# Differential attention on eight cores: score steps of one key tile instead of two

## The edit

A step now holds one key tile, and so two score banks. Even tiles use banks 0 and 1, odd tiles banks 2 and 3. The scores of a step wait for the exponential that last read their own pair of banks. The two buffers of exponentials keep their size and hold four steps, and the exponential of step n waits for the values of step n-4. The planner keeps a list of steps whose values are due, up to three; it puts a step's values as soon as its exponential is planned to be ready, or when the list is longer than three. It plans the filling up to a new target time and has new costs for a step.

```diff
--- before.py
+++ after.py
@@ -119,8 +119,7 @@
                             lo, hi = span_of(st, si, kt, h, j)
                             if lo < hi:
                                 tiles.append(KeyTile(st, si, kt, lo * 128, hi * 128, si == j))
-                        if tiles:
-                            unit.append(tiles)
+                        unit += [[t] for t in tiles]
                 for use, tiles in enumerate(unit):
                     mine.append(Step(no, j, h, tuple(tiles), not mine, False, len(loads), use))
                     no += 1
@@ -711,8 +710,8 @@
 
     def step_cost(self, s):
         n = max(t.hi - t.lo for t in s.tiles) / 2400.0
-        sc = 0.1 + n * (2 if s.h < EXACT else 1) + sum({"oth": 0.03, "own": 0.16}[t.st] for t in s.tiles if t.edge)
-        va = 0.12 + sum(2 * (t.hi - t.lo) / 128 * 0.03 for t in s.tiles)
+        sc = 0.07 + n * (2 if s.h < EXACT else 1) + sum({"oth": 0.03, "own": 0.16}[t.st] for t in s.tiles if t.edge)
+        va = 0.08 + sum(2 * (t.hi - t.lo) / 128 * 0.03 for t in s.tiles)
         ex = [0.2 + 2 * (t.hi - t.lo) / 1200.0 for t in s.tiles]
         return sc, va, ex
 
@@ -726,7 +725,7 @@
             ends.append(end - ex[1])
         ends.append(end)
         ready = end + 0.18
-        self.done["exp", s.no] = end + 0.18
+        self.done["exp", s.no] = self.on_bank[s.tiles[0].kt % 2] = end + 0.18
         self.done["p", s.no] = ready
 
     def landed(self, s, what):
@@ -736,6 +735,17 @@
         if what == "k":
             return max(self.done.get(("st", ("k", s.j, st, s.h // 2)), 1e9) for st in ("own", "oth")) + KV_LANDS
         return max(self.done.get(("st", ("v", s.j, st, tt)), 1e9) for st in ("own", "oth") for tt in range(4)) + KV_LANDS + 1.0
+
+    def bank_free(self, s):
+
+        return self.on_bank.get(s.tiles[0].kt % 2, 0.0)
+
+    def due(self, early):
+
+        if not self.pend or self.value_time(self.pend[0]) > self.t + early:
+            return False
+        self.values(self.pend.pop(0))
+        return True
 
     def value_time(self, s):
         at = max(self.done["p", s.no], self.landed(s, "v"))
@@ -857,7 +867,7 @@
         tw = {j: sum(weight_of(i) for i in tail(j)) for j in SLOTS}
         tw[LAST] -= sum(weight_of(i) for i in last_products())
         self.starts, self.head_ends = {}, 1e9
-        prev = None
+        self.pend, self.on_bank, self.lead_share = [], {}, 1.0
         for j in SLOTS:
             self.act_less = 0.0 if j < 3 else ACT_LESS
             self.starts[j] = self.t
@@ -887,51 +897,53 @@
                             self.t += 0.05
                     self.force = False
 
-                if prev is not None:
-                    while self.t + SLACK < max(self.done["exp", prev.no], self.landed(s, "k")):
-                        self.force = self.landed(s, "k") > 1e8
-                        if not self.urgent() and not self.fill():
-                            self.t += 0.05
-                    self.force = False
-                    self.t = max(self.t, self.done["exp", prev.no])
+                while self.t + SLACK < max(self.bank_free(s), self.landed(s, "k")):
+                    self.force = self.landed(s, "k") > 1e8
+                    if not self.urgent() and not self.due(0.0) and not self.fill():
+                        self.t += 0.05
+                self.force = False
+                self.t = max(self.t, self.bank_free(s))
                 k = next(n for n in range(i, len(self.steps[j])) if self.steps[j][n].last) - i
-                self.head_ends = self.t + 2.8 * (k + 1) if j < LAST else 1e9
+                self.head_ends = self.t + 1.42 * (k + 1) if j < LAST else 1e9
                 self.scores(s)
-                if prev is not None:
-                    while self.t + SLACK < self.value_time(prev):
-                        self.force = self.value_time(prev) > 1e8
+                self.pend.append(s)
+                while len(self.pend) > 3:
+                    while self.t + SLACK < self.value_time(self.pend[0]):
+                        self.force = self.value_time(self.pend[0]) > 1e8
                         if not self.urgent() and not self.fill():
                             if not self.force:
                                 break
                             self.t += 0.05
                     self.force = False
-                    self.values(prev)
-                prev = s
+                    self.values(self.pend.pop(0))
+                after = self.steps[j][i + 1] if i + 1 < len(self.steps[j]) else s
+                target = max(self.done["exp", s.no] - 0.75, self.bank_free(after) if after is not s else 0.0)
                 e += sum(self.step_cost(s)[2])
                 self.lead_share = 1.0 - (e / total_e) * 1.03 if j < LAST else 0.0
                 goal = total_g * e / total_e
                 while True:
-                    if self.urgent():
+                    if self.urgent() or self.due(0.05):
                         continue
                     behind = self.spent - spent0 < goal
-                    waiting = self.t + SLACK < self.done["exp", s.no]
+                    waiting = self.t + SLACK < target
                     if not behind and not waiting:
                         break
                     if not behind and self.spent - spent0 > goal + AHEAD_MAX:
                         break
-                    if behind and self.t > self.done["exp", s.no] + LATE_MAX and self.spent - spent0 > goal - BEHIND_MAX:
+                    if behind and self.t > target + LATE_MAX and self.spent - spent0 > goal - BEHIND_MAX:
                         break
                     if not self.fill():
-                        if self.t + 0.05 < self.done["exp", s.no] and (behind or waiting):
+                        if self.t + 0.05 < target and (behind or waiting):
                             self.t += 0.05
                             continue
                         break
             self.head_ends = 1e9
             self.drain(self.lead)
-        while self.t < self.value_time(prev):
-            if not self.urgent() and not self.fill():
-                self.t += 0.05
-        self.values(prev)
+        while self.pend:
+            while self.t < self.value_time(self.pend[0]):
+                if not self.urgent() and not self.fill():
+                    self.t += 0.05
+            self.values(self.pend.pop(0))
         self.attention_end = self.t
         self.act_less = -0.2
         self.attention = False
@@ -1305,7 +1317,7 @@
                 if s.use == 0:
                     e.wait_ge(S["vb", vk], N["vb", vk][s.load])
                 e.wait_ge(act, nACT["exp", s.no, s.tiles[-1].kt % 2])
-                vb, pt = vbufs[vk], PTs[s.no % 2]
+                vb, pt = vbufs[vk], PTs[s.no % 4 // 2][:, s.no % 2, :]
                 for c in range(2):
                     if s.first:
                         free(4 + c)
@@ -1313,7 +1325,7 @@
                     for i, (t, qb) in enumerate(blocks):
                         kv = (4 if t.st == "own" else 0) + t.kt
                         a0 = (4 + c) * 512 + qb * ACOL
-                        ins = e.matmul(ps[:, a0:a0 + VCOL], lhsT=pt[:, t.kt % 2, c * 512 + qb * 128:c * 512 + (qb + 1) * 128],
+                        ins = e.matmul(ps[:, a0:a0 + VCOL], lhsT=pt[:, c * 512 + qb * 128:c * 512 + (qb + 1) * 128],
                                        rhs=vb[:, kv, :], start=(s.first and i == 0), stop=(s.last and i == len(blocks) - 1))
                 ins.then_inc(pe, 1)
                 nPE.mark(("values", s.no))
@@ -1493,16 +1505,16 @@
                 nACT.mark("lam")
             elif kind == "S":
                 s = item[1]
-                pt = PTs[s.no % 2]
+                pt = PTs[s.no % 4 // 2][:, s.no % 2, :]
                 if s.no == 0:
                     e.wait_ge(S["const"], N["const"]["all"])
-                if s.no >= 2:
-                    e.wait_ge(pe, nPE["values", s.no - 2])
+                if s.no >= 4:
+                    e.wait_ge(pe, nPE["values", s.no - 4])
                 for t in s.tiles:
                     par = t.kt % 2
                     col = (((s.j - t.si) * 2 + (t.st == "own")) * 4 + t.kt) * HEADS + s.h
                     e.wait_ge(pe, nPE["scores", s.no, par])
-                    e.activation(out=pt[:, par, :].rearrange("p (c q) -> p c q", c=2)[:, :, t.lo:t.hi],
+                    e.activation(out=pt.rearrange("p (c q) -> p c q", c=2)[:, :, t.lo:t.hi],
                                  in_=ps[:, 2 * par * 512:(2 * par + 2) * 512].rearrange("p (c q) -> p c q", c=2)[:, :, t.lo:t.hi],
                                  func=AF.Exp, bias=bmt[:, col:col + 1], scale=1.0).then_inc(act, 1)
                     nACT.mark(("exp", s.no, par))
```

## What the kernel has to compute

```python
def hybrid_layer(x, mem, layer_idx, w_in, b_gate, pool_w, pool_scale, ...):
    proj = jnp.einsum('bsd,de->bse', x, w_in)          # widths 8 x 512 and 3 x 1024
    pool_u, pool_z, dq_, dk_, dv_, diff_z, mq_, mem_z, gates = parts
    ...
    # branch A: causal pooling, windows 2/4/8/16
    lam = exp(sum(lambda_q1 * lambda_k1)) - exp(sum(lambda_q2 * lambda_k2)) + lam_init
    q, k: (b, s, DIFF_HEADS, 2, DIFF_QK_DIM);  v: (b, s, DIFF_HEADS, DIFF_V_DIM)
    att = differential_attention(q, k, v, lam)         # branch B
    att = rms_norm(att, diff_norm_g) * (1.0 - lam_init)
    o_diff = att.reshape(b, s, BRANCH_WIDTH) * jax.nn.silu(diff_z)
    ...
    # branch C: attention to 256 memory tokens, 4 heads
    y = jnp.einsum('bsnc,ncd->bsnd', o, w_branch)
    g = jax.nn.sigmoid((gates + b_gate).reshape(b, s, N_BRANCH, d))
    merged = jnp.sum(g * y, axis=2)
    out = jnp.einsum('bsd,de->bse', merged, w_out)
    return layer_norm(DEEPNORM_ALPHA * x + out, ln_out_g, ln_out_b)

def differential_attention(q, k, v, lam):              # one block of 128 queries
    sc = jnp.einsum('bqhcd,bkhcd->bhcqk', q_blk, k) * scale
    dist = q_pos[:, None] - k_pos[None, :]
    bias = -slopes[:, None, None] * dist[None]
    sc = jnp.where((dist >= 0)[None, None, None], sc + bias[None, :, None], -jnp.inf)
    p = jax.nn.softmax(sc, axis=-1)
    a = p[:, :, 0] - lam * p[:, :, 1]
    return jnp.einsum('bhqk,bkhe->bqhe', a, v)
```

## Baseline

| | |
|---|---|
| time, median of 3 runs (lowest to highest) | 2538.53 us (2536.33 to 2540.99) |
| the profiled execution: its time | 2537.03 us |
| span of its slowest core (core 7); fastest core | 2535.5 us; 2525.7 us |
| mean granted TensorE clock, every core | 0.934 to 0.937 |
| TensorE matmul busy | 2164.4 us, 85% |
| TensorE weight load busy | 1084.0 us, 43% |
| ScalarE busy | 1737.3 us, 69% |
| VectorE busy | 1116.6 us, 44% |
| GpSimd busy | 502.3 us, 20% |
| chain that ended last | PE 68%, DVE 9%, issue 8%, ACT 5%, DMA 4%, POOL 3% |

### Profiler output for the unedited kernel

How to read it: one execution, slowest core, us unless ns; L and a number is a source line. 1 busy time by engine, 2 the same in 40 slices (tenths; PEclk the granted TensorE clock), 3 DMA queues, 4 the chain that set the end, 5 groups by cost and what they waited for, 6 DMA issues and landing times.

```text
span 2535.5 us, 66078 instructions; the slowest of 8 cores (2525.7 to 2535.5 us)
## 1 busy us (share of the span) xinstructions
PE 2164.4 (85%) x22232; PEld 1084.0 (43%) x22232; DVE 1116.6 (44%) x1851; ACT 1737.3 (69%) x2090; POOL 502.3 (20%) x436
## 2 busy tenths in 40 slices
PE   4675778799888997899978999989989988998974
PEld 2342344444444444444434444444444444444442
DVE  5263372732474236733275425355542264244204
ACT  2353575688667776677757677867788857878880
POOL 2131131322121112211122112122121121122102
PEclk9777889899999998899989999999999999999977
DMA  8687788887664456444644555455734553464440
GB/s 213 125 170 180 183 188 198 191 187 155 202 184 115 111 145 205 148 116 119 195 135 128 156 155 163 110 147 156 221 105 116 167 154 96 115 180 122 117 127 34
DMA packets 411563, 382.56 MB, mean 151 GB/s; under 512 B 251952, under 2 KB 318896, under 8 KB 405040
## 3 DMA queue, kind: packets, MB, share of 16 engines
q1 hardware_dynamic: 403824, 352.08, 49.3%
q0 software_dynamic: 7424, 26.25, 7.2%
HBM read 336.45 MB, written 83.76 MB: 166 GB/s over the span
## 4 chain that ended last, share of the span: by engine, by line
PE 68%; DVE 9%; issue 8%; ACT 5%; DMA 4%; POOL 3%; SPq 1%; DVEq 0%; ACTq 0%; POOLq 0%
PE ps L1243 41%; PE ps L1316 13%; PE ps L1284 9%; ACT sb_pt L1505 4%; PE ps L1295 1%; POOL sb_mvr L1913 1%; PE ps L1348 1%; DMA sb_kbuf<-ktd 1%; DMA ktd<-sb_sto 1%; PE ps L1338 1%; DVE sb_stt L1553 1%; DVE sb_fb L1823 1%; PE ps L1288 1%; DVE sb_stt L1555 1%; DMA sb_small<-small 1%
## 5 line engine op out<-in xcount | busy, mean ns | idle before, releaser
L1505 ACT ACTIVATE sb_pt<-ps,sb_small 128x1024 bf16<-128x1024 f32 (+3 forms) x1604 | 1461.0, 962 | 564.6 <-PE ps L1284 260.9
L1243 PE MATMUL ps<-sb_xTt,sb_wr 128*128 128x512 bf16 x2592 | 655.7, 386 | 48.3 <-DVE sb_rm L1758 12.1
L1316 PE MATMUL ps<-sb_vbuf,sb_pt 128*128 128x65 bf16 x10580 | 486.1, 198 | 43.6 <-DVE sb_maps L1623 28.7
L1316 PEld LDWEIGHTS ps<-sb_vbuf,sb_pt 128*128 128x128 bf16 x10580 | 391.3, 100 | 207.2 <-issue 203.4
L1284 PE MATMUL ps<-sb_QX,sb_kbuf 32*128 32x512 bf16 (+3 forms) x1600 | 290.7, 358 | 102.3 <-ACT sb_pt L1505 75.8
L1243 PEld LDWEIGHTS ps<-sb_xTt,sb_wr 128*128 128x128 bf16 x2592 | 228.3, 99 | 285.4 <-issue 88.9
L1284 PE MATMUL ps<-sb_QT,sb_kbuf 32*128 32x512 bf16 (+3 forms) x1608 | 290.5, 356 | 63.9 <-ACT sb_pt L1505 53.1
L1831 DVE SCALAR_TENSOR_TENSOR sb_fb<-sb_fb,ps 128x512 f32<-128x512 f32 x192 | 131.9, 687 | 345.0 <-PE ps L1243 258.1
L1913 POOL TENSOR_TENSOR sb_mvr<-sb_mvr,sb_expo 128x1 f32<-128x1 f32 x100 | 145.4, 1454 | 598.4 <-DVE sb_mvr L1561 593.2
L1243 PE MATMUL ps<-sb_xT,sb_wr 128*128 128x512 bf16 x768 | 200.8, 400 | 5.8 <-DVE sb_sto L1459 1.4
L1284 PEld LDWEIGHTS ps<-sb_QX,sb_kbuf 32*128 32x128 bf16 x1600 | 80.8, 91 | 268.8 <-issue 266.4
(11 more groups left out here) (127 smaller groups left out, 2176.2 us busy)
## 6 DMA issues: line engine op xcount, KB each, us to landing
sb_wr<-wbf_cb SPq DMA_DIRECT2D x412, 256.0 KB, 3.3
sb_kbuf<-ktd SPq DMA_DIRECT2D x218, 128.0 KB, 3.5
sb_vbuf<-vd SPq DMA_DIRECT2D x218, 128.0 KB, 4.4
sb_wbr<-wbf_br SPq DMA_DIRECT2D x64, 384.0 KB, 3.7
sb_row<-x_own SPq DMA_DIRECT2D x32, 512.0 KB, 6.3
hres<-sb_row SPq DMA_DIRECT2D x32, 512.0 KB, 5.7
sb_row<-x_oth SPq DMA_DIRECT2D x32, 512.0 KB, 5.9
sb_wv<-wbf_out SPq DMA_DIRECT2D x16, 1024.0 KB, 7.8
```

What stands on the lines that cost most here:

```text
L1243: ins = e.matmul(bank(k, n), lhsT=pairs[i][0], rhs=pairs[i][1], start=(i == 0), stop=(i == len(pairs) - 1))
L1316: ins = e.matmul(ps[:, a0:a0 + VCOL], lhsT=pt[:, t.kt % 2, c * 512 + qb * 128:c * 512 + (qb + 1) * 128], rhs=vb[:, kv, :], start=(s.first ...
L1505: e.activation(out=pt[:, par, :].rearrange("p (c q) -> p c q", c=2)[:, :, t.lo:t.hi], in_=ps[:, 2 * par * 512:(2 * par + 2) * 512].rearran ...
```

## Forecast, written ahead of the run

The prediction took TensorE to bound the attention stretch: about 140 us of added score time less 90 us of vanished waits gave a net +50 us, so about 2588 us, within 2525 to 2655.

## Timing with the edit

The kernel after takes 2717.70 us (median of 3 runs, 2711.98 to 2718.95) against 2538.53 us before (2536.33 to 2540.99). The ratio is 1.07, with a 95% interval of 1.0671 to 1.0728: slower.

A forecast was written before the change was run, and what follows sets the result against it.

The forecast's parts named there:

- TensorE bounds the attention stretch: From 300 to 2400 us TensorE was taken as the bound, busy for 1892 of 2100 us, ScalarE for 1555.
- Scores of one tile lose the side-by-side streaming of two tiles: Four score matmuls run side by side on four row groups, 0.33 to 0.40 us; one tile's two still hold 0.29.
- A pair costs 0.20 us more as two half steps, 140 us in all: On TensorE, two one-tile steps cost about 0.57 us where two tiles together cost 0.37; about 140 us more in sum.
- The narrower tiles and the distance terms add only 35 us: Some 560 tiles under 512 columns and the distance terms of three heads add perhaps 35 us on TensorE.
- 520 pairs of full width: 2090 matmuls 512 wide make 1045 tiles, about 520 pairs, hence 104 us more on TensorE.
- Waits worth 90 us disappear: Of 118 us that score matmuls wait for exponentials, perhaps 80 us goes, and some 10 us at the value matmuls.
- The range of 2525 to 2655 us: Whole kernel: 2588 us expected within this range; chances slower 0.78, faster by over 0.2% 0.17, within 0.2% 0.05.
- A mistimed plan: Rival from the follow-up runs: the planner prices a one-tile step too low; repricing would give 2600 us or less; no chance given.

## Afterwards

### Why the prediction was wrong

The main cause: with one key tile to a step, TensorE goes over from the full array to its 32-row groups 1537 times instead of 817, and each such visit with 512-column scores costs 0.42 to 0.43 us (0.10 to enter, 0.22 to stream, 0.10 to leave), whether it brings two score matmuls or four. Splitting the scores alone, in the kernel before with nothing else changed, made it 1.0727 times as long (1.0689 to 1.0765); the whole change made it 1.07 times as long (1.0671 to 1.0728).

- **TensorE bounds the attention stretch: right.** Added TensorE time came through to the end. On core 3 TensorE's busy time rose by 323 us (2159.8 to 2482.5), its idle time fell by 139, and the span rose by 184.
- **Scores of one tile lose the side-by-side streaming of two tiles: right in kind.** With one visit kept but the four matmuls on two row groups, the set took 0.54 us instead of 0.33, and the kernel 1.0405 times as long, 103 us.
- **A pair costs 0.20 us more as two half steps, 140 us in all: this is the step that failed.** It is 0.41 us for a pair of full width (2 x 0.417 instead of 0.425), and the busy time rose by 323 us. Three readings made it too small. A step of one tile was priced at 0.29 us from a row of the chain with two score matmuls. That row was a set of four, of which the chain names two, and the chain goes on with VectorE behind it; a step of one tile holds the chain for 0.32. A pair was priced at 0.37, a mean of 0.33 and 0.40, but the pair whose cost counts is the one that does not wait, 0.33. And the cost of leaving the 32-row groups, 0.10 us, lies in the row of whatever comes next and was not counted. It could be read before the change: sixteen value matmuls behind scores took 0.60 us, while value matmuls follow one another at 0.030 us, 0.48 for sixteen.
- **The narrower tiles and the distance terms add only 35 us: wrong in the same way.** The forecast's 520 pairs of full width come to 213 us at 0.41, so some 110 of the 323 us are the rest (an estimate). The two edges do not shrink with the tile: what follows scores starts 0.317 us behind 512 columns and 0.157 behind 128, 0.053 less for each 128 columns, which leaves 0.10. And the mask matmuls of the diagonal tiles, which the sum did not have, run on the full array: with tiles split each tile crosses to them by itself, 47 us.
- **Waits worth 90 us disappear: more idle time went, 139 us, and most of it not for the reason given.** Score matmuls no longer wait for exponentials (129 us before, 9 after); values wait 46 us instead. But with the scores split alone, without late values or more buffers, the score matmuls' wait was down to 17 us and the idle time down by 98 us (367 to 270, core 1; the whole change took 127 off on that core). With the four score matmuls on two row groups, in one visit as before, it was down by 49 us: waits shrink when TensorE has more to do. And with all the buffering kept and the scores of a pair back to back again (806 visits), the kernel took 2549 to 2551 us, against 2529 to 2540 before. TensorE was idle for 87 us less there (core 3) and busy for 90 more: 47 us because the masks still went tile by tile, and some 35 us in second tiles that started late, which the profile counts as busy for the most part. So no time was won by the buffering in these runs; what it gives with the masks behind all four scores is not shown.
- **The range of 2525 to 2655 us** failed with the price. The added time was set 183 us too low (140 for 323) and the idle time that goes 49 us too low (90 for 139), so the two errors partly cancel: 2588 + 183 - 49 = 2722 us, against 2718 measured.
- A mistimed plan is not the cause: with the half step priced 0.14 us higher in the planner, the kernel took 1.082 times as long as before.

### What to carry to other kernels

Small matmuls that run side by side on row groups are worth it by the visit, so count the visits: here the edges cost 0.20 us, as much as the stream, and two 512-column matmuls in one visit (0.42 us) are hardly cheaper than two on the full array (2 x 0.216 = 0.43). Do not split such a set to fit another engine's rhythm when TensorE is the bound, and keep full-array matmuls such as masks out of its middle: scores and masks tile by tile took 0.93 us, four scores and then four masks 0.56. Price a piece of work by start times that include what follows it, and compare the same follower behind another piece; a group's mean duration hides it. Compare the counts of matmuls and weight loads before reading a busy time: 381 missing records made it some 40 us too low here.

### What the runs showed of the hardware that was not expected

- The edges: projection to projection 0.216 us, projection to scores 0.312; values to values 0.030, values to scores 0.126; scores to anything on the full array 0.317. In every kernel that was traced they were within 0.31 to 0.32 us, and with the four scores on two row groups the edges stayed while the stream doubled (0.54 us).
- Weights for a matmul on the full array behind another are loaded under the running one (0.22 us ahead of value matmuls behind a projection); at the change between the full array and the 32-row groups, either way, the load starts 0.01 us ahead of its matmul. That this is why the edges cost 0.10 us is likely and not shown.
- Four score matmuls in one visit come to 4 x 0.216 / 0.425 = 2.0 times the rate of the full array in this stream of mixed work. The Trainium skill, page "TensorE: Matmul & The Clock Gate", section "Measured speedup vs the span model", gives 3.07 times for four such tiles of 512 columns; here the measured number decides, with the way in and out counted.
